# Input weight loaded by columns, four modulation buffers, and another order of events in the input stage

**Profile.** The page is one execution under the profiler, slowest core; times in us unless marked ns, Lnnn a source line. Parts: engine busy times, 40 slices in busy tenths (PEclk is TensorE's granted clock), DMA queues, the critical chain, the costliest instruction groups (busy, mean ns, idle before and its releaser), DMA issues.

```text
span 1442.5 us, 19298 instructions; the slowest of 8 cores (1436.8 to 1442.5 us)
## 1 busy us (share of the span) xinstructions
PE 1124.3 (78%) x6186; PEld 544.6 (38%) x6289; DVE 592.0 (41%) x1095; ACT 598.2 (41%) x1232; POOL 387.4 (27%) x332
## 2 busy tenths in 40 slices
PE   0268875567999887999999917876786658999998
PEld 0124432333443333444444413433443324444443
DVE  0112332665554553643333322227476536333332
ACT  2034543557999996321121114456564323112111
POOL 1201101112221442523433410121033234343243
PEclk9879998788999998999999958988687569999999
DMA  9960101662000300974373861012002259661602
GB/s 160 175 122 22 60 30 34 112 105 43 2 1 1 59 1 28 232 121 57 60 117 50 192 167 34 13 33 56 1 1 23 23 106 196 92 96 34 106 23 95
DMA packets 62181, 103.97 MB, mean 72 GB/s; under 512 B 12452, under 2 KB 32708, under 8 KB 62084
## 3 DMA queue, kind: packets, MB, share of 16 engines
q0 software_dynamic: 35680, 64.02, 28.4%
q1 hardware_dynamic: 26404, 38.72, 9.9%
HBM read 153.55 MB, written 11.70 MB: 115 GB/s over the span
## 4 chain that ended last, share of the span: by engine, by line
PE 63%; DVE 11%; DMA 10%; ACT 7%; issue 6%; POOL 2%; DVEq 1%; POOLq 0%; SPq 0%; ACTq 0%
PE pbig_p L983 15%; PE psm_p L972 15%; PE pbig_p L682 5%; PE pst_s L841 5%; PE ppo_s L849 3%; DMA wi_S<-w_in 3%; PE pbig_p L696 3%; DMA waba_S<-w_ada 2%; PE pbig_p L951 2%; PE pbig_p L688 2%; PE psm_p L672 2%; DMA xt_P<-xp 1%; DMA xmid_S<-xs 1%; DMA o_n<-Cst_P 1%; ACT Eb_S L1146 1%
## 5 line engine op out<-in xcount | busy, mean ns | idle before, releaser
L1146 ACT ACTIVATE Eb_S<-pst_s,ssk_S 128x512 bf16<-128x512 f32 x288 | 172.5, 718 | 12.2 <-PE pst_s L841 11.9
L841 PE MATMUL pst_s<-QT_S,KT_S 96*128 96x512 bf16 x288 | 110.4, 385 | 6.6 <-ACT Eb_S L1146 3.4
L983 PE MATMUL pbig_p<-wd_P,ub_P 128*128 128x512 bf16 x501 | 111.6, 379 | 0.6
L983 PE MATMUL pbig_p<-wd_S,ub_S 128*128 128x512 bf16 x501 | 111.6, 379 | 0.6
L972 PE MATMUL psm_p<-h2T_S,wu_S 128*128 128x512 bf16 x502 | 111.3, 379 | 0.5
L972 PE MATMUL psm_p<-h2T_P,wu_P 128*128 128x512 bf16 x502 | 111.3, 379 | 0.5
L1781 POOL TENSOR_TENSOR xmid_P<-xmid_P,tmp_P 128x1024 f32<-128x1024 f32 x32 | 75.0, 2345 | 131.7 <-DVE tmp_P L1628 131.7
L1207 ACT ACTIVATE rl_P<-psm_p 128x512 bf16<-128x512 f32 x64 | 38.2, 597 | 171.9 <-PE psm_p L972 170.5
L1207 ACT ACTIVATE rl_S<-psm_p 128x512 bf16<-128x512 f32 x64 | 38.2, 597 | 171.6 <-PE psm_p L972 170.1
L1781 POOL TENSOR_TENSOR xmid_S<-xmid_S,tmp_S 128x1024 f32<-128x1024 f32 x32 | 75.0, 2345 | 127.4 <-DVE tmp_S L1628 127.4
L849 PE MATMUL ppo_s<-Eb_S,V_S 128*128 128x512 bf16 x266 | 100.9, 381 | 8.4 <-DVE poc_S L1486 8.3
(11 more groups left out here) (422 smaller groups left out, 1986.3 us busy)
## 6 DMA issues: line engine op xcount, KB each, us to landing
xt_S<-xs SPq DMA_DIRECT2D x16, 512.0 KB, 4.8
wabb_S<-w_ada POOLq DMA_DIRECT2D x8, 1024.0 KB, 8.4
wu_S<-w_up POOLq DMA_DIRECT2D x4, 2048.0 KB, 18.9
wd_S<-w_dn POOLq DMA_DIRECT2D x4, 2048.0 KB, 29.1
wu_P<-w_up POOLq DMA_DIRECT2D x4, 2048.0 KB, 20.3
wd_P<-w_dn POOLq DMA_DIRECT2D x4, 2048.0 KB, 29.0
wi_S<-w_in POOLq DMA_DIRECT2D x8, 684.0 KB, 30.5
wi_P<-w_in POOLq DMA_DIRECT2D x8, 684.0 KB, 23.7
```

The source lines that it names most:

```text
L841: mm = pe.matmul(ps[:, col:col + w], lhsT=J.KT[0:96, h, kt * 128:(kt + 1) * 128], rhs=J.QT[0:96, h, q0:q0 + w], start=True, stop=True)
L983: mm = pe.matmul(pb[:, nb * 512:(nb + 1) * 512], lhsT=ub[:, fb, cols], rhs=wd[:, fb, nb * 512:(nb + 1) * 512], start=fb == 0, stop=fb == 7)
L1146: e = act.activation(out=J.Eb[n % J.NE][:, col:col + w], in_=where[(j, "st", n)][:, col:col + w], func=AF.Exp, scale=J.ssk[:, kt, h:h + 1])
```

**Starting point.**

| | before |
|---|---|
| time, median of 3 runs | 1447.67 us (1441.74 to 1476.14) |
| profiled execution | 1444.37 us |
| its span, slowest core | 1442.5 us (cores 1436.8 to 1442.5) |
| PE busy | 1124.3 us (78%) |
| ACT / DVE / POOL busy | 598.2 / 592.0 / 387.4 us |
| chain that ended last | PE 63%, DVE 11%, DMA 10%, ACT 7%, issue 6% |
| PE busy in 40 slices, tenths | 0268875567999887999999917876786658999998 |
| DMA busy in 40 slices, tenths | 9960101662000300974373861012002259661602 |
| median landing: wi_S chunk of 684 KB, waba_S block of 1024 KB | 30.5 us, 19.7 us |

**Computes.**

```python
h = RMSNorm(x) * (1 + scale1) + shift1            # modulation: SiLU(cond) @ w_ada + b_ada
mq, mk, mv, mo, gates, q_lat, kv_lat, k_rope = split(h @ w_in)   # 4 x 512, 16, 384, 256, 32 columns
hm = bidirectional chunkwise mLSTM(mq, mk, mv, gates), normed, * sigmoid(mo)
ckv = RMSNorm(kv_lat); q = RMSNorm(q_lat) @ w_q_up; k, v = ckv @ w_kv_up
ha = softmax attention(q, k, v)
x += gate1 * (concat(hm, ha) @ w_out)
x += gate2 * (relu(RMSNorm(x) * (1 + scale2) + shift2) @ w_mlp_up)^2 @ w_mlp_down
```

**Change tried.** The input weight is loaded as five column blocks (queries, keys, values, output gate, and the 688 columns of latents and gates) and each kind of projection waits only for its own block. The modulation weight gets four buffers in another region (over qT, ktok, v1 and motok), so none of its loads waits; VectorE writes the ones column of v1 after the modulation, and ScalarE waits for that. In the list of events "proj" is split into "kv", "mo" and "lat", "latent" (the transposition of the normed latents) is an event of its own, "turn" goes by quarters, and S's groups 0 and 1 have an order of their own, in which the first four tiles do kv, then mo, then lat, with the norms and transpositions of the next group between.

```diff
-    l_wab = [signal("l_wab%d" % i, 16) for i in range(4)]
-    l_wi = [signal("l_wi%d" % c, 16) for c in range(8)]
+    l_wab = [signal("l_wab%d" % i, 16) for i in range(6)]
+    l_wi = [signal("l_wi%d" % b, 16) for b in range(5)]
...
-            B.at = hT_at
-            J.wab = two("waba", [128, 8, 512], BF16)
+            B.at = keep
+            J.wab = two("waba", [128, 8, 512], BF16, 4)
+            assert B.at <= mix
...
+        def late(ti):
+            if ti:
+                yield "latent", ti - 1
+            yield "lat", ti
+
         for ti in range(4):
             yield "norm", ti
-        yield "turn", 0
+        for k in range(4):
+            yield "turn", (0, k)
+        yield "query", 0
         for g in range(NG):
-            if g < 2:
-                yield "query", g
-            for tt in range(4):
-                if g + 1 < NG and tt < 2:
+            tiles = range(4 * g, 4 * g + 4)
+            ahead = g + 1 < NG
+            if J.isS and g == 0:
+                for ti in tiles:
+                    yield "kv", ti
+                    yield "norm", ti + 4
+                for ti in tiles:
+                    yield "mo", ti
+                    yield "turn", (1, ti)
+                yield "lat", 0
+                yield "query", 1
+                yield from late(1)
+                yield "kv", 4
+                yield from late(2)
+                yield "kv", 5
+                yield from late(3)
+                for ti in (4, 5):
+                    yield "norm", 2 * ti
+                    yield "kv", ti + 2
+                    yield "norm", 2 * ti + 1
+                    if ti == 4:
+                        yield "latent", 3
+                        yield "mo", 4
+                        yield "lat", 4
+                    else:
+                        yield "mo", 5
+                        yield from late(5)
+                for ti in (6, 7):
+                    yield "turn", (2, 2 * ti - 12)
+                    yield "mo", ti
+                    yield "turn", (2, 2 * ti - 11)
+                    yield from late(ti)
+                continue
+            if J.isS and g == 1:
+                continue
+            for ti in tiles:
+                tt = ti % 4
+                if ahead and tt < 2:
                     yield "norm", 4 * g + 4 + 2 * tt
                     yield "norm", 4 * g + 5 + 2 * tt
-                yield "proj", 4 * g + tt
-                if g + 1 < NG and tt == 2:
-                    yield "turn", g + 1
+                yield "kv", ti
+                if ahead and tt > 1:
+                    yield "turn", (g + 1, 2 * tt - 4)
+                if is_own(ti):
+                    yield "mo", ti
+                yield from late(ti)
+                if ahead and tt > 1:
+                    yield "turn", (g + 1, 2 * tt - 3)
+            if g == 0:
+                yield "query", 1
+        yield "latent", J.NT - 1
...
-            q.wait_ge(*l_wab[b % 2].of(b))
-            by_feature(ps, jobs[0].wab[b % 2]).then_inc(*ada_pe("blk", b))
+            q.wait_ge(*l_wab[b].of(b))
+            by_feature(ps, jobs[0].wab[b]).then_inc(*ada_pe("blk", b))
...
-                    q.wait_ge(*l_wi[c].of(j))
+                    q.wait_ge(*l_wi[0].of(j))
...
+                q.wait_ge(*l_wi[1 + nb].of(j))
...
+            if J.isS:
+                q.wait_ge(*in_dve.of(j, "v1"))
             act.copy(out=J.v1[:, ti, :, 0:128], in_=pb[:, 512:1024].rearrange("p (h d) -> p h d", h=4)).then_inc(*in_act(j, "v", ti))
...
-            q.wait_ge(*ada_pe.of("blk", b - 2))
-            pool.dma_start(out=S.wab[b % 2][:], in_=wa_v[:, :, b * 512:(b + 1) * 512]).then_inc(*l_wab[b % 2](b))
+            pool.dma_start(out=S.wab[b][:], in_=wa_v[:, :, b * 512:(b + 1) * 512]).then_inc(*l_wab[b](b))
...
-        for c in range(8):
-            nc.gpsimd.dma_start(out=J.wi[:, c, :], in_=wi_v[:, c, :]).then_inc(*l_wi[c](J.s))
+        for b in range(5):
+            cols = slice(b * 512, b * 512 + 512 if b < 4 else 2736)
+            nc.gpsimd.dma_start(out=J.wi[:, :, cols], in_=wi_v[:, :, cols]).then_inc(*l_wi[b](J.s))
```

More of the change, by code:

```diff
@@ L650, in tensor_in, with turn @@
         pe, j = nc.tensor, J.s
[L652 to L662, removed]
+        def turn(g, k):
+            pt, freed = trs.take((j, "hT", g, k), in_dve, j, "hT", g, 2 * k + 1)
+            q.wait_ge(*freed)
+            q.wait_ge(*in_dve.of(j, "xn", 4 * g + 3))
+            for c in (2 * k, 2 * k + 1):
+                for tt in range(4):
+                    at = (c % 2) * 512 + tt * 128
+                    mm = pe.transpose(pt[:, at:at + 128], J.xnb[tt][:, c * 128:(c + 1) * 128], identb[:])
+            mm.then_inc(*in_pe(j, "hT", g, k))
         def query(g):
@@ L670, in query, with keys @@
                     q.wait_ge(*in_dve.of(j, "hT", g, c))
-                    q.wait_ge(*l_wi[c].of(j))
+                    q.wait_ge(*l_wi[0].of(j))
                     mm = pe.matmul(ps[:, :], lhsT=J.wi[:, c, h * 128:(h + 1) * 128], rhs=hT[:, c, :], start=c == 0, stop=c == 7)
                 mm.then_inc(*in_pe(j, "q", g, h))
-        def proj(ti):
+        def keys(ti):
             hT, ts = J.hTg[ti // 4 % 2], slice(ti % 4 * 128, (ti % 4 + 1) * 128)
@@ L683, in proj, with gate @@
             mm.then_inc(*in_pe(j, "kv", ti))
-            if is_own(ti):
-                pb, freed = big.take((j, "mo", ti), in_act, j, "mo", ti)
-                q.wait_ge(*freed)
-                for c in range(8):
[L688 to L691, removed]
+        def gate(ti):
+            hT, ts = J.hTg[ti // 4 % 2], slice(ti % 4 * 128, (ti % 4 + 1) * 128)
+            pb, freed = big.take((j, "mo", ti), in_act, j, "mo", ti)
+            q.wait_ge(*freed)
+            q.wait_ge(*l_wi[3].of(j))
+            for c in range(8):
+                mm = pe.matmul(pb[:, 0:512], lhsT=hT[:, c, ts], rhs=J.wi[:, c, 1536:2048], start=c == 0, stop=c == 7)
+            mm.then_inc(*in_pe(j, "mo", ti))
+        def proj(ti):
+            hT, ts = J.hTg[ti // 4 % 2], slice(ti % 4 * 128, (ti % 4 + 1) * 128)
             pb, freed = big.take((j, "lat", ti), in_dve, j, "latf", ti)
             q.wait_ge(*freed)
+            q.wait_ge(*l_wi[4].of(j))
             for (o0, o1, cb) in ((0, 512, 2048), (512, 688, 2560)) if is_own(ti) else ((512, 816, 2432),):
@@ L724, in tensor_in @@
             if what == "turn":
-                turn(i)
+                turn(*i)
             elif what == "query":
                 query(i)
-            elif what == "proj":
+            elif what == "kv":
+                keys(i)
+            elif what == "mo":
+                gate(i)
+            elif what == "lat":
                 proj(i)
-        latent(J.NT - 1)
+            elif what == "latent":
+                latent(i)
         if J.isS:
@@ L781, in modulation @@
             q.wait_ge(*freed)
-            q.wait_ge(*l_wab[2 + b % 2].of(b))
+            q.wait_ge(*l_wab[4 + b % 2].of(b))
             by_feature(ps, J.wgb[b % 2]).then_inc(*ada_pe("ada2", b))
@@ L1027, in query, with keys @@
                 act.copy(out=J.qT[:, h, g * 512:(g + 1) * 512], in_=where[(j, "q", g, h)][:, :]).then_inc(*in_act(j, "q", g, h))
-        def proj(ti):
-            k2 = ti % 2
+        def keys(ti):
             pb = where[(j, "kv", ti)]
@@ L1033, in proj, with gate @@
             act.mul(out=J.ktok[:, ti, :], in_=pb[:, 0:512], mul=RS).then_inc(*in_act(j, "k", ti))
+            if J.isS:
+                q.wait_ge(*in_dve.of(j, "v1"))
             act.copy(out=J.v1[:, ti, :, 0:128], in_=pb[:, 512:1024].rearrange("p (h d) -> p h d", h=4)).then_inc(*in_act(j, "v", ti))
-            lf, ls = J.latf[k2], J.lss[k2]
[L1036 to L1047, removed]
+        def gate(ti):
+            mof = J.mof[ti % 2]
+            q.wait_ge(*in_pe.of(j, "mo", ti))
+            q.wait_ge(*in_pool.of(j, "mo", ti - 2))
+            act.activation(out=mof[:], in_=where[(j, "mo", ti)][:, 0:512], func=AF.Exp, scale=-1.0).then_inc(*in_act(j, "mo", ti))
+            q.wait_ge(*in_act.of(j, "mo", ti))
+            act.activation(out=mof[:], in_=mof[:], func=AF.Ln, bias=1.0, scale=1.0).then_inc(*in_act(j, "mo2", ti))
+            q.wait_ge(*in_act.of(j, "mo2", ti))
+            act.activation(out=mof[:], in_=mof[:], func=AF.Exp, scale=-1.0).then_inc(*in_act(j, "sig", ti))
+        def proj(ti):
+            k2 = ti % 2
+            lf, ls = J.latf[k2], J.lss[k2]
             q.wait_ge(*in_dve.of(j, "latf", ti))
@@ L1261, in norm, with turn @@
             dve.tensor_scalar(out=J.xnb[ti % 4][:], in0=J.xt[ti % 2][:], scalar1=J.ssb[ti % 2][:, 0:1], scalar2=None, op0=ALU.mult).then_inc(*in_dve(j, "xn", ti))
-        def turn(g):
+        def turn(g, k):
             q.wait_ge(*in_pe.of(j, "lat", (g - 2) * 4 + 3))
-            for c in range(8):
+            for c in (2 * k, 2 * k + 1):
                 q.wait_ge(*in_pe.of(j, "hT", g, c // 2))
@@ L1294, in proj @@
```

(15 more changed lines are left out.)

**After the run.** Change in run time: -1.2%.

The changed kernel takes 1430.15 us (median of 19 runs) beside 1451.65 us of the kernel before in the same rounds; the ratio is 0.9883, 95% interval 0.9863 to 0.9904, so 1.2% or some 17 us less. The medians lie 21.5 us apart because they take in slow runs of both kernels as well, while the ratio compares fast runs alone.

What follows compares the result with a forecast made beforehand. The prediction took the loads, with all 16 DMA engines full, to bound the latent job's input stage until 85 us. Its sum was 1447.7 - 20 - 4 - 3, about 1420 us, with 1406 to 1435 as the range.

Steps and rivals of the forecast that it cites:

- The load as the bound: Latent job's input stage: until 85 us only loads bound it, DMA engines full; column weight takes 41 us, ending near 93.
- The modulation buffers: Start of the latent job's input stage: modulation blocks land no earlier, as the 16 DMA engines are already full.
- 20 us ahead at the end of the load: Latent job's input stage, near 100 us: three key-value steps, three gates, one transposition ahead, 22.6 us, less one latent step, 2.4.
- 4 us from the third group's transpositions: Latent job's input stage, after the load: splitting these transpositions saves some 4 us of TensorE's short gaps.
- The context job: Context job's input stage: its weight is there early, so it gains only from the split and order, some 3 us.
- the 27 of the forecast: Whole kernel: total gain forecast, 20 and 4 us in the latent job's input stage plus 3 us in the context job.

**Why the prediction was right in kind, and where its sum went wrong.**

**The main cause.** The kernel gains because TensorE works on keys, values and output gates of four tiles of 128 tokens while the input weight is still loading, and for that it needs both the column blocks and an order that does one kind of projection for four tiles before the next. With the columns and the old order the ratio was 0.9989 (0.9955 to 1.0022); with the new order and the weight by rows it was 0.9969 (0.9923 to 1.0016); together it was 0.9883 (0.9863 to 0.9904). At the end of the input stage of the latent job (the 2048 latent tokens that each core does first) the parts alone gave 2.4 and 4.4 us, together 15.0 (239.2 to 224.2 us), so 8 us exist only in the combination.

**The load as the bound: right.** The forecast said that the traffic doesn't get lighter and that column blocks load slower than rows: 41 us, ending near 93, with the first near 60. In the kernel with the columns and the old order, where TensorE waits for every block, it was 42.3 us from the last modulation block to the last column block, used at 94.1 us, against 33.1 us and 84.2 us by rows (means). In the changed kernel the first block is used at 57.5 to 62.8 us. A load that ends some 10 us later went with a shorter stage, since most of the work no longer waits for its end.

**The modulation buffers: right.** The four modulation buffers in place of two were expected to move nothing. The last modulation block was used at 51.1 us before and 51.9 after, and with the old waits put back at 50.5.

**20 us ahead at the end of the load: too large.** The sum had all keys, values and gates of four tiles and the transpositions of the second group (tiles 4 to 7) done at 100 us, 20 us ahead. They were done at 107.5 us, 15.7 us ahead. The old kernel has the same set of work done at about 123.2 us, an estimate from its mean times: the second group's transpositions end at 125.0 us, plus one key-value step and one gate, less three latent steps (3.45 + 1.73 - 3 x 2.33). The keys and values came in time (88.7 us on core 0, 89 forecast), but the transpositions waited 5.2 to 8.0 us on every core for a normed tile. The norms stand behind the evictions of keys and values on ScalarE, which can't start before the value block lands near 74 us, and each x tile (128 tokens of the input) loads only once one of two buffers is free. ScalarE on core 0 of the changed kernel waited for two of them:

```profile
88.75 1.06 ACT L1078 ACTIVATE junk_S<-xt_S 128x1024 bf16<-128x1024 f32 x1 [2.36 <-DMA xt_S<-xs]
...
94.56 1.06 ACT L1078 ACTIVATE junk_S<-xt_S 128x1024 bf16<-128x1024 f32 x1 [3.11 <-DMA xt_S<-xs]
```

The x tiles asked for on core 0 from 55 to 110 us landed in 5.8 to 8.9 us, most of it beside the weight, against 3.6 to 5.3 us from 100 to 240 us on core 0 of the kernel before. The sum took the norms for free. Here x comes from SyncE's queue and the weight from GpSimd's, and the DMA share stood at 1.14 from 70 to 80 us. This agrees with the Trainium skill, "DMA: Bandwidth & Descriptors", section "Issuing engines are not separate DMA queues": loads that different engines start run on the same 16 DMA engines and interleave.

The idle cost more than itself: the granted clock was 0.50 from 97 to 101 us on core 0, the lower level of 1.2 GHz, and the first gates behind the idle took 3.62 us for eight matmuls instead of 1.89. With the norms moved ahead of the keys the idle was gone, yet the transpositions started at 98.0 us instead of 98.1 (means), since ScalarE now held the first evictions for 6.99 us (core 2) while x loaded. Only the clock's part came back, 2.5 us at the first latents and 1.6 at the stage's end. What limits there looks like x beside the weight with two x buffers, not the place of the norms alone. That last step is read from traces; more x buffers weren't tried.

**4 us from the third group's transpositions: this step failed.** The forecast took the wait of 4.4 us in the transpositions of tiles 8 to 11 for saved once they go by quarters. They stand ahead of tile 8's latents, and there nothing was saved: the lead shrank from 15.7 us at 107.5 us to 12.0 us where tile 8 starts its latents (189.0 to 177.0 us). On core 0 before, then on core 0 of the changed kernel:

```profile
173.94 1.92 PE L661 MATMUL ptr_p<-identb,xnb_S 128*128 128x128 bf16 x16 [4.36 <-DVE hTg_S L1267]
```

```profile
153.67 0.61 PE L710 MATMUL ptr_p<-identb,xnb_S 128*128 128x128 bf16 x8 [1.60 <-ACT qlnT_S L1126]
...
157.57 0.33 PE L760 MATMUL ptr_p<-identb,qlnb_S 128*128 128x128 bf16 x3 [1.11 <-DVE hTg_S L1334]
...
166.44 0.33 PE L760 MATMUL ptr_p<-identb,qlnb_S 128*128 128x128 bf16 x3 [2.63 <-DVE hTg_S L1334]
```

The wait moved from the group's own transpositions to those of the latents between its quarters, which share the PSUM buffers that VectorE evicts. In the interleaved second group each tile's latents are also transposed right after the next tile's keys, and TensorE waits some 0.5 us for VectorE and 0.6 us for GpSimd each time. In all it idles 11.8 us from the end of the second group's transpositions to tile 8's latents, where the old kernel idled 8.0 us, and the difference of 3.8 us accounts for the loss. The new order with the weight by rows idles 11.9 us there, so this comes from the order and not from the loads.

**The fourth group's transpositions (tiles 12 to 15): a gain that the sum didn't have.** From tile 8's latents to the stage's end the kernel gained 3.0 us (50.2 to 47.2 us). The new order with the weight by rows gained the same (47.2 us), and the columns with the old order took 49.8 us. That the sum's 4 us are near these 3.0 is luck: they were put on another group.

**The context job: less than half.** For the same split and order in the job that each core does second (1024 context tokens) the forecast gave 3 us. Its input stage got 1.3 us shorter (104.7 to 103.4 us). The wait of 4.4 us in its second group's transpositions went, but a new one of 3.1 us stands ahead of its second query heads. Its 8 us wait after the second tile, where the norms of the next group wait for x, stands as before (8.02 and 7.97 us on core 0).

**The sum.** 15.0 and 1.3 us are 16.3, beside the 17 us of the timed runs and the 27 of the forecast. The direction, the bound and the main mechanism were right. Of the sum's terms, the 20 us measured 15.7, in the stretch of the 4 us 3.7 were lost, the 3 us measured 1.3, and 3.0 us came from where nothing was forecast. The time lies inside the range because the range was wide enough for this.

**What to carry to other kernels.**

A weight that arrives in pieces should be cut along the dimension by which it is used, and the work must be ordered so that each piece feeds many tiles before the next is needed: either half alone was worth little here (2.4 and 4.4 us of 15.0). When work is pulled into a load's shadow, put every input of that work on the clock as well, small ones too, because they share the DMA engines with the big load. And an idle stretch that is filled can come back as another wait on the same in-order engine; look at where the next event starts, not at the gap. Cutting a group of transpositions into quarters doesn't remove its wait either, where other transpositions between the quarters need the same PSUM buffers.

**What the runs showed that was not expected.**

- Two cores of one die ran the dense stretch at a lower clock in the profiled execution of the changed kernel (0.80 and 0.78 from 110 to 180 us, the others 0.98; 0.81 on to 224 us), and they left that stage 10 us later. The Trainium skill, "TensorE: Matmul & The Clock Gate", section "Part 1: The HAM clock gate (the "warmup" mystery)", tells of a peak-current limit that holds a whole die at 13/16 of the clock (0.81); the size agrees with the rows of those two cores, but cores 6 and 7 of the same die stood at 0.98, so why those two is open.
- The two parts don't add: 2.4 and 4.4 us alone, 15.0 together.
- Moving the norms ahead of the keys removed 5.2 to 8.0 us of idle ahead of the second group's transpositions, and they started no earlier (98.0 us, 98.1 in the changed kernel); the stage ended 1.6 us earlier.
- The order alone gained 3.0 us behind tile 8, and lost on the way there: it idles 11.9 us from the second group's transpositions to tile 8's latents, where the old order idles 8.0.
